# Neighbourhood attention: a new order of products, scores and copies, with the recurrence's input read during the projection

**Profile.** One profiled execution on the slowest core, in us unless ns is written; L12 is line 12 of the kernel. 1 busy time (PEld: TensorE's weight loads), 2 busy tenths in 40 slices (PEclk: granted clock), 3 DMA queues, 4 the chain that ended last, 5 costly groups with the idle time before them and its releaser, 6 DMA issues. The chain is left out here.

```text
span 4071.6 us, 52270 instructions
## 1 busy us (share of the span) xinstructions
PE 3694.0 (91%) x22354; PEld 2982.3 (73%) x22354; DVE 1764.8 (43%) x1935; ACT 1060.2 (26%) x1471; POOL 212.6 (5%) x120
## 2 busy tenths in 40 slices
PE   7999568989899999999998999468988989999998
PEld 5888446468777888888886888346477768888886
DVE  3112757566343332333326222757666243333334
ACT  2000421556234111111114100322465141111113
POOL 0000003012000000000000000003021000000000
PEclk8999779999999999999999999679999999999999
DMA  8423542021431111111113632442032211111111
GB/s 251 109 81 117 195 143 65 7 62 49 159 99 47 32 31 46 41 36 31 31 36 124 144 96 77 162 137 61 11 82 85 87 47 47 46 46 46 46 46 47
DMA packets 294248, 316.11 MB, mean 78 GB/s; under 512 B 42334, under 2 KB 261066, under 8 KB 293834
## 3 DMA queue, kind: packets, MB, share of 16 engines
q1 hardware_dynamic: 268458, 264.81, 21.9%
q0 software_dynamic: 6912, 30.15, 2.4%
q10 hardware_dynamic: 18720, 18.88, 1.4%
HBM read 241.62 MB, written 68.97 MB: 76 GB/s over the span
## 5 line engine op out<-in xcount | busy, mean ns | idle before, releaser
L566 PE MATMUL psum<-h_hi,lead_hi 128*128 128x512 f32 (+1 forms) x1432 | 392.5, 369 | 14.5 <-DVE h_lo L1090 8.4
L566 PE MATMUL psum<-h_lo,lead_hi 128*128 128x512 f32 (+1 forms) x1432 | 390.6, 368 | 0.0
L566 PE MATMUL psum<-h_hi,lead_lo 128*128 128x512 f32 (+1 forms) x1432 | 390.4, 368 | 0.0
L1213 DVE SCALAR_TENSOR_TENSOR y<-psum,mods,y 128x1024 f32<-128x1024 f32 (+1 forms) x264 | 260.4, 1014 | 249.6 <-PE psum L566 248.7
L566 PEld LDWEIGHTS psum<-h_hi,lead_hi 128*128 128x128 f32 x1432 | 251.4, 190 | 62.9 <-issue 10.5
L1178 ACT CAST f_whi<-lead_raw 128x1024 fp32r<-128x1024 f32 x44 | 46.3, 1053 | 941.7 <-PE psum L566 932.2
L566 PEld LDWEIGHTS psum<-h_lo,lead_hi 128*128 128x128 f32 x1432 | 251.3, 190 | 45.9
L566 PEld LDWEIGHTS psum<-h_hi,lead_lo 128*128 128x128 f32 x1432 | 250.8, 190 | 46.2
L566 PE MATMUL psum<-h_hi,w_hi 128*128 128x512 f32 (+1 forms) x856 | 229.3, 370 | 39.3 <-DVE w_lo L827 26.3
L716 DVE COPY lin_stage<-psum 128x1280 f32<-128x1280 f32 (+1 forms) x48 | 68.9, 1435 | 440.0 <-PE psum L566 440.0
L1226 DVE TENSOR_TENSOR f_hid<-f_silu,psum 128x1280 f32<-128x1280 f32 (+1 forms) x44 | 59.6, 1354 | 460.1 <-PE psum L566 335.5
(11 more groups left out here) (284 smaller groups left out, 6134.5 us busy)
## 6 DMA issues: line engine op xcount, KB each, us to landing
lead_raw<-in_w_ffn_in SPq DMA_DIRECT2D x88, 512.0 KB, 6.2
ada_w<-in_w_ada SPq DMA_DIRECT2D x30, 1024.0 KB, 11.4
lead_raw<-in_w_in SPq DMA_DIRECT2D x48, 512.0 KB, 5.3
proj_cm<-lin_stage POOLq DMA_DIRECT2D x38, 640.0 KB, 4.2
f_raw<-in_w_ffn_out SPq DMA_DIRECT2D x44, 512.0 KB, 3.8
ada_w<-in_w_ada ACTq DMA_DIRECT2D x18, 1024.0 KB, 6.0
na_qk<-proj_cm SPq DMA_DIRECT2D x48, 320.0 KB, 6.7
hg_pj<-proj_cm SPq DMA_DIRECT2D x20, 640.0 KB, 9.5
```

The costliest lines, as they stand in the source:

```text
L566: ins = nc.tensor.matmul(out[:, t0:t0 + tn], w, h[:, t0:t0 + tn], start=start and n == 0, stop=stop and n == 2)
L1213: ins = nc.vector.scalar_tensor_tensor(out=y[:, o, t0:t1], in0=sets(o + 1)[:, t0:t1], scalar=gate[:, o, m:m + 1], in1=y[:, o, t0:t1], op0= ...
```

**Timings so far.**

| what | us |
|---|---|
| median of 3 runs | 4077.9 (4077.05 to 4081.13) |
| profiled execution | 4073.3, span 4071.6 |
| TensorE busy over the span | 3694.0 (91%) |
| VectorE busy over the span | 1764.8 (43%) |
| ScalarE busy over the span | 1060.2 (26%) |
| 865 to 1070 (neighbourhood attention of layer 0 and its edges), of 205.00 | TensorE 177.46, VectorE 126.92, ScalarE 127.86, granted clock 0.95 |
| 2935 to 3130 (the same of layer 1), of 195.00 | TensorE 177.99, VectorE 131.52, ScalarE 120.95, granted clock 0.96 |
| 410 to 425 (start of HGRN of layer 0), of 15.00 | TensorE 0.00, ScalarE 10.28, DMA share 0.92 |

**Reference program.**

```python
for l in range(2):
    p = split(modulate(x) @ w_in[l])          # 3072 columns, 1280 of them for HGRN
    hg = hgrn2(silu(q), lb + (1 - lb) * sigmoid(f), i) * silu(g)   # chunks of 64 tokens, both directions
    gq = softmax(q k^T * 64**-0.5) v          # 6 heads
    # neighbourhood attention, 6 heads of 64, grid of 16 rows x 64 columns, window 8 x 16, plus all context keys
    na = softmax(concat(q k_window^T * 64**-0.5 + bias, q k_ctx^T * 64**-0.5)) concat(v_window, v_ctx)
    y = concat(hg, gq, na) @ w_out[l]
    x = layer_norm(...); x = layer_norm(... swiglu(x) ...)
```

**Change tried.** In neighbourhood attention the product of the group in front now stands directly behind each turn, and the scores of tile n+2 stand behind that product. The copy of a tile's first turned group stays on ScalarE; the copy of its second group moves to VectorE, at the end of VectorE's round n: inverse(n), negmax(n+2), result(n-1), copy of the second group of n. A new semaphore counts VectorE's copies.

A buffer of eight units (`Stream`) lives across stages. The projection reads HGRN's first eight units back into it from unit 16 on, and ScalarE applies Silu to the two query units there; `hgrn` itself reads only the two gate units. The same memory serves as the front's `x_cm` and as `y`.

```diff
@@ -312,6 +312,29 @@
         self.s_turned.done(1 if self.pieces else 0)
 
 
+class Stream:
+
+    BLOCKS = 8
+
+    def __init__(self, k, stack):
+        self.k = k
+        self.x = k.sb(stack, "stream", [P, KB, NT])
+        self.s_ld = [k.sem(f"hg_block_loaded{i}") for i in range(self.BLOCKS)]
+        self.s_q = k.sem("hg_queries_silu")
+
+    def load(self, sp, s_st):
+
+        for i in range(self.BLOCKS):
+            u = HG_COL // P + i
+            sp.wait_ge(s_st[u % 2].h, s_st[u % 2].at(16 * (u // 2 + 1)))
+            sp.dma_start(self.x[:, i], self.k.pj_dram[:, u]).then_inc(self.s_ld[i].h, 16)
+
+    def queries(self, act):
+        for blk in range(2):
+            act.wait_ge(self.s_ld[blk].h, self.s_ld[blk].at(16))
+            self.k.nc.scalar.activation(self.x[:, blk], self.x[:, blk], ACT.Silu).then_inc(self.s_q.h, 1)
+
+
 class Lead:
 
 
...
@@ -685,11 +708,19 @@
                 bias.spread(sp)
                 if widths:
                     for u in range(4, units):
+                        if u == MIDDLE:
+                            stream.load(sp, s_st)
                         load(u, u % 2, u // 2)
                 else:
-                    with sp.Fori(2, units // 2) as i:
+                    with sp.Fori(2, MIDDLE // 2) as i:
                         for s in range(2):
                             load(i * 2 + s, s, i)
+                    stream.load(sp, s_st)
+                    with sp.Fori(MIDDLE // 2, units // 2) as i:
+                        for s in range(2):
+                            load(i * 2 + s, s, i)
+                    for u in range(units // 2 * 2, units):
+                        load(u, u % 2, u // 2)
                 bias.store(sp)
 
             @block.scalar
...
@@ -699,6 +730,7 @@
                     act.wait_ge(s_mm.h, s_mm.at(1) + u)
                     nc.scalar.copy(w_hi[s][:], raw[:, s]).then_inc(s_hi.h, 1)
                 in_turn(act, units, hi, 1)
+                stream.queries(act)
 
             @block.vector
             def _(dve):
...
@@ -1368,6 +1400,8 @@
         groups += [(n, keys[i:i + 4]) for i in range(0, len(keys), 4)]
     n_g = len(groups)
     of_tile = [[x for x in range(n_g) if groups[x][0] == n] for n in range(N)]
+    first_copy = [x for n in range(N) for x in of_tile[n][:1]]
+    later_copy = [x for n in range(N) for x in of_tile[n][1:]]
     biased = [sum(tiles[i % n_t][3] is not None for i in range(n + 1)) for n in range(N)]
 
     def width(t):
...
@@ -1407,6 +1441,12 @@
         def y_banks(b):
             return (k.set_a, k.set_b)[b % 2][:, 0:tokens]
         low = slice(HD, P)
+
+        def copied(e, x):
+            if x in first_copy:
+                e.wait_ge(s_pt.h, s_pt.at(first_copy.index(x) + 1))
+            else:
+                e.wait_ge(s_ptd.h, s_ptd.at(later_copy.index(x) + 1))
         with nc.Block() as block:
             @block.sync
             def _(sp):
...
@@ -1466,7 +1506,7 @@
                     if x == of_tile[n][0]:
                         pe.wait_ge(s_p.h, s_p.at(n + 1))
                     if x >= 2:
-                        pe.wait_ge(s_pt.h, s_pt.at(x - 1))
+                        copied(pe, x - 2)
                     for i, (col, rows, _) in enumerate(keys):
                         ins = nc.tensor.transpose(turned(x)[0:rows, i * P:(i + 1) * P], pr[:, n % 2, col:col + rows], k.ident[:])
                     ins.then_inc(s_t.h, 1)
...
@@ -1476,7 +1516,7 @@
                     h = n // n_t
                     if x == of_tile[n][0] and n >= 2:
                         pe.wait_ge(s_o.h, s_o.at(n - 1))
-                    pe.wait_ge(s_pt.h, s_pt.at(x + 1))
+                    copied(pe, x)
                     for i, (_, rows, tile) in enumerate(keys):
                         ins = nc.tensor.matmul(out(n), pt[0:rows, x % 2, i * P:(i + 1) * P], v6[0:rows, tile, h * HD:(h + 1) * HD],
                                                start=x == of_tile[n][0] and i == 0, stop=x == of_tile[n][-1] and i == len(keys) - 1)
...
@@ -1492,10 +1532,10 @@
                 for x in range(n_g):
                     n = groups[x][0]
                     turn(x)
+                    if x:
+                        product(x - 1)
                     if x == of_tile[n][0] and n + 2 < N:
                         scores(n + 2)
-                    if x:
-                        product(x - 1)
                 product(n_g - 1)
                 for b in range(3):
                     if b == 2:
...
@@ -1540,8 +1580,6 @@
                     copy(xs[0])
                     if n + 1 < N:
                         probs(n + 1)
-                    for x in xs[1:]:
-                        copy(x)
                     if n % n_t == 1 and n // n_t + 1 < HEADS:
                         stage(n // n_t + 1)
                 act.wait_ge(s_yt.h, s_yt.at(2))
...
@@ -1562,6 +1600,14 @@
                     if n >= 2:
                         dve.wait_ge(s_p.h, s_p.at(n - 1))
                     nc.vector.tensor_reduce(nb[:, n % 2:n % 2 + 1], score(n)[:, 0:width(t)], axis=AX.X, op=ALU.max, negate=True).then_inc(s_nb.h, 1)
+
+                def copy(x):
+                    dve.wait_ge(s_t.h, s_t.at(x + 1))
+                    if x >= 2:
+                        dve.wait_ge(s_pv.h, s_pv.at(x - 1))
+                    for c0, c1, rows in spans(groups[x][1]):
+                        ins = nc.vector.tensor_copy(pt[0:rows, x % 2, c0:c1], turned(x)[0:rows, c0:c1])
+                    ins.then_inc(s_ptd.h, 1)
 
                 def inverse(n):
                     dve.wait_ge(s_p.h, s_p.at(n + 1))
...
@@ -1587,6 +1633,8 @@
                         negmax(n + 2)
                     if n:
                         result(n - 1)
+                    for x in of_tile[n][1:]:
+                        copy(x)
                 result(N - 1)
                 for b in (0, 2):
                     dve.wait_ge(s_yt.h, s_yt.at(b + 1))
...
@@ -2245,7 +2295,8 @@
     groups = ([4] if ctx else []) + [1, 2, 0, 3]
     with ExitStack() as st:
         sem = k.stage_sems(st)
-        pj = k.sb(st, "hg_pj", [P, 10, NT])
+        pj = stream.x
+        gates = k.sb(st, "hg_gates", [P, 2, NT])
         uk = k.sb(st, "key_use", [P, 2, N])[:]
         ok = k.sb(st, "key_other", [P, N])[:]
         uq = k.sb(st, "query_use", [P, 2, N])[:]
...
@@ -2327,8 +2379,8 @@
         with nc.Block() as block:
             @block.sync
             def _(sp):
-                for i in (0, 1, 2, 3, 4, 5, 6, 7, 8, 9):
-                    sp.dma_start(pj[:, i], k.pj_dram[:, HG_COL // P + i]).then_inc(s_ld[i].h, 16)
+                for i in range(2):
+                    sp.dma_start(gates[:, i], k.pj_dram[:, HG_COL // P + 8 + i]).then_inc(s_ld[8 + i].h, 16)
                 sp.dma_start(levels[:], k.a["c_levels"].rearrange("d p n -> p d n")).then_inc(s_mk.h, 16)
                 for u in range(n_m):
                     mod.load(sp, u)
...
@@ -2344,9 +2396,6 @@
 
             @block.scalar
             def _(act):
-                for blk in range(2):
-                    after(act, s_ld[blk], 16)
-                    nc.scalar.activation(pj[:, blk], pj[:, blk], ACT.Silu).then_inc(s_q.h, 1)
                 for i in range(4):
                     d, blk = divmod(i, 2)
                     after(act, s_ld[2 + i], 16)
...
@@ -2382,7 +2431,7 @@
                         mod.copy(act, u)
                 for blk in range(2):
                     after(act, s_ld[8 + blk], 16)
-                    nc.scalar.activation(pj[:, 8 + blk], pj[:, 8 + blk], ACT.Silu).then_inc(s_sg.h, 1)
+                    nc.scalar.activation(gates[:, blk], gates[:, blk], ACT.Silu).then_inc(s_sg.h, 1)
                 for t in range(0, TT, 2):
                     after(act, s_kt, t + 1)
                     nc.scalar.copy(kdt[:, :, t], k.psum[:, 4 + t % 3].rearrange("p (d c) -> p d c", d=2)).then_inc(s_ka.h, 1)
...
@@ -2724,29 +2771,35 @@
 def build(nc, a, out):
     with ExitStack() as top:
         k = Kernel(nc, top, a, out)
+        home = ExitStack()
+        stream = Stream(k, home)
         with ExitStack() as st:
             h_hi = k.sb(st, "h_hi", [P, KB, NT], F32R)
             h_lo = k.sb(st, "h_lo", [P, KB, NT], F32R)
             lead = Lead(k, st)
-            front(k, h_hi, h_lo, [(0, 0, 2)], lead.of_linear(0, h_hi, h_lo))
-            project_in(k, 0, h_hi, h_lo, lead)
+            front(k, h_hi, h_lo, [(0, 0, 2)], lead.of_linear(0, h_hi, h_lo), stream.x)
+            project_in(k, 0, h_hi, h_lo, lead, stream)
         for l in range(DEPTH):
             ctx = l < DEPTH - 1
             tokens = NT if ctx else SEQ
+            hgrn(k, l, ctx, MOD_PARTS[l]["hgrn"], stream)
+            home.close()
             mix(k, l, ctx, MOD_PARTS[l])
+            stream = Stream(k, home)
+            y = stream.x
             with ExitStack() as st:
                 h_hi = k.sb(st, "h_hi", [P, KB, NT], F32R)
                 h_lo = k.sb(st, "h_lo", [P, KB, NT], F32R)
```

(35 more changed lines are left out.)

**Predicted.** Neighbourhood attention was taken to be bound by TensorE's list before the change. Layer 1 at +48 us, layer 0 at +40 and the earlier recurrence at -14 gave net about +74 us: 4152 us, range 4115 to 4190.

**Effect.** New time over old: 1.0228, so slower.

The kernel after takes 4171.37 us (4167.29 to 4174.29, 4 runs) against 4077.48 (4072.09 to 4081.13, 4 runs): ratio 1.0228, 95% interval 1.0213 to 1.0242, or 93.9 us more. The profiled execution has a span of 4165.6 us, 94.0 more than before.

What follows compares the result with a forecast made beforehand.

Steps and rivals of the forecast that it cites:

- a chain that closes within one tile: Neighbourhood attention: scores, bias, maximum, result, copy and product run in series within one tile, 1.0 us over 3.03 per tile.
- The size of the chain: Neighbourhood attention: +48 us over 48 rounds of layer 1, +40 us over 36 rounds of layer 0.
- the product of three key blocks: TensorE's product of a wide tile's second group in neighbourhood attention: about 0.6 us.
- the wide round: Neighbourhood attention, tiles with a third key block: the series from scores to scores takes about 4.3 us.
- the narrow round: Neighbourhood attention: with shorter bias, maximum and scores and no second piece, the series takes about 3.7 us.
- The escape of rounds that meet a context tile: Layer 0's neighbourhood attention: these rounds do not grow; six per head, 36 in all, grow by about 1.1 us each.
- The recurrence that starts earlier: Start of the recurrence: units and Silu already there, some 7 us less per layer, -14 us in all.
- The strongest way to the other side: Neighbourhood attention: TensorE's remaining work covers VectorE's chain, loop below 3.03 us, kernel about 4064 us; chance of faster 0.07.

**Why the prediction was right.**

**The cause.** The kernel after is slower because two moves that cost little or nothing alone close a chain together. TensorE's scores of tile n+3 stand behind the product of the second group of tile n; that product needs VectorE's copy of the group; the copy stands behind the maximum of tile n+2 in VectorE's list; and that maximum needs the scores of n+2. So in the rounds of layer 1, and in six of the ten rounds of a head in layer 0, scores, bias, maximum, result, copy and product run one after the other: 4.61 us in a wide round of layer 1 (832 keys, and three key blocks in the second group), 4.17 on average. Before, TensorE's own list had set 3.03: it was busy 136.90 of the 140.00 us from 2985 to 3125, and in the kernel after 151.77 of the 190.00 us from 3025 to 3215. The kernel before took 4077.48 us. With the second groups' copies put back on ScalarE alone the kernel took 4067.69; with the scores alone put back ahead of the product 4060.81; and with nothing moved but the copy, from behind VectorE's maximum to ahead of it, 4070.81, against 4171.37 with the whole change. With both parts in neighbourhood attention undone, and the early reads kept, it took 4063.02. The pair therefore costs 108.4 us (4171.37 less 4063.02), of which the maxima show 105.5: the time from the first to the last, both layers summed.

**The forecast of a chain that closes within one tile** held: the direction, and the order of its links, are those of the timeline after. VectorE takes its instructions in the order of its list: the copy starts only behind the result (3068.66, then 3068.86) though its input, the turned group, was ready long before, as the turn ran from 3066.72 to 3067.21 in the same round. The Trainium skill says so too ("Perfetto Trace Analysis", the section on the per-instruction lifecycle, which calls VectorE's and ScalarE's queues strict FIFO); these rows agree for VectorE.

**The size of the chain was too small**: 88 us were forecast for both layers, and the maxima show 105.8. Two terms fell short, so nothing cancelled. The first is the product of three key blocks. It was put at 0.6 us, from a row of the weight loads for two blocks (0.54); from its start to the scores behind it a wide round took 0.96 (3069.51 to 3070.47), where a product of two blocks took 0.47 (3061.47 to 3061.94). The kernel before already showed both lengths, three blocks (six matmuls) and two (four):

```profile
883.35 0.92 PE L1481 MATMUL psum<-na_v,na_pt 128*128 128x64 f32 x6
...
957.09 0.56 PE L1481 MATMUL psum<-na_v,na_pt 128*128 128x64 f32 x4
```

That makes the wide round 4.61 us and not 4.3; the narrow round (768 keys, two blocks) was right, 3.7 forecast and 3.72 measured (bias at 3051.56 and 3055.28). The second is TensorE's clock, which the sum put at nothing. From the second head on, rounds at the same place in a head are alike within 0.03 us where the clock stayed at 1.00; the rounds that met the low clock took 8.1 us more in sum in layer 0 and 1.7 in layer 1. So an estimate from the starts of the maxima is 10 us for the clock and 96 for the chain itself.

**The escape of rounds that meet a context tile**, which have a short or no VectorE chain, held: six rounds of each head of layer 0 were forecast to grow by about 1.1 us, and at full clock six grew, by 0.98 to 1.34 us, while the other four of the ten changed by -0.46 to +0.45. One that escaped: a bias at 939.47 is followed by the next at 942.09, 2.62 us later.

**The recurrence that starts earlier** was forecast at 14 us. With both parts in neighbourhood attention undone 14.6 us of gain are left, and the first sigmoid moved by 7.2 and 7.1 us against the projection's last copy.

**The strongest way to the other side**, that TensorE's remaining work would cover the chain, fell: in the wide round TensorE stood idle 1.02 us for the copy, as the scores that could fill the wait are the very work that stands behind it. That way, forecast at about 4064 us, is what the kernel takes when the scores stand ahead: 4060.81.

**Splitting copies over two engines.** The Trainium skill ("TensorEngine Tiling (Array Packing)", section PSUM Bottleneck) advises to use both ScalarE and VectorE to empty PSUM. Here the split alone gave 4060.81 us against 4063.02 without it, with intervals that overlap (0.9935 to 0.9969 and 0.9946 to 0.9974 of the kernel before), so no gain is shown. ScalarE wasn't what bound the stage (busy 99.24 us of 140.00 in layer 1 before, TensorE 136.90). With the product ahead of the scores, the copy's place in VectorE's list decided 100.6 us.

**What to carry to other kernels.**

When work moves to an engine with spare time, don't ask how busy that engine is but what stands ahead of the work in its list, and what waits for its output; follow the arrows from one tile to the next, and if they come back to their start within one tile, add up the links: where that sum is longer than the busiest engine's own work, it is the new time per tile. Two changes that each cost little can close such a loop together, so a merged change has to be read as a whole. Here the place alone was the cure: the short copy that others wait for went ahead of the long maximum.

**What the runs showed of the hardware that was not expected.**

**TensorE's clock fell in the loop with short gaps.** Before, the granted clock was 1.00 in every stretch of 10 us from 880 to 1040. After, it is below that in nine of the 21 from 870 to 1080, which hold layer 0's tiles. One fall in layer 1, busy time by stretch (us, PE, PEld, DVE, ACT, POOL, granted clock, DMA share, GB/s):

```profile
3075.00:3077.00 2.00, 2.00 (x11) 1.75 (x10) 0.57 (x1) 0.00 (x0) 0.00 (x0) 0.62 0.03 8
3077.00:3078.00 1.00, 1.00 (x7) 1.00 (x6) 0.97 (x2) 0.00 (x0) 0.00 (x0) 0.50 0.00 0
3078.00:3079.00 1.00, 1.00 (x7) 1.00 (x8) 0.91 (x5) 0.00 (x0) 0.00 (x0) 0.55 0.00 0
3079.00:3080.00 1.00, 1.00 (x10) 0.86 (x8) 0.00 (x0) 0.70 (x2) 0.00 (x0) 1.00 0.00 0
```

The clock stands at 0.50, its 1.2 GHz level, and goes back to 1.00, its 2.4 GHz level. Ahead of the fall TensorE had idled about 1 us in each round. A product of eight matmuls (four key blocks) takes 1.80 us in there and 1.00 after it:

```profile
3076.83 1.80 PE L1521 MATMUL psum<-na_v,na_pt 128*128 128x64 f32 x8
...
3081.09 1.00 PE L1521 MATMUL psum<-na_v,na_pt 128*128 128x64 f32 x8
```

The missing clock of the affected 10 us stretches sums to 17.0 us in layer 0 (seven at 0.83, one at 0.82, one at 0.67) and 5.1 in layer 1 (three at 0.83); so at most 22 of the 108 us are the clock's. Comparing like rounds, as above, gives about 10. The falls went with the gaps: with the copy ahead of the maximum TensorE waited 4.1 us in sum in layer 1 (39.9 in the kernel after), and the same work ran at 1.00 from 870 to 1035 and from 2985 to 3115. The Trainium skill ("TensorE: Matmul & The Clock Gate", section on PSUM-queue depth-cycling) describes, for another kernel, short idle spells between groups of matmuls that make the clock swing between its two levels; this trace agrees, with gaps of about 1 us per round. Yet in layer 1 the clock stayed at 1.00 in 17 of the 20 stretches from 3025 to 3225, with gaps of the same kind; what decides between them no run shows.

**GpSimd's mask addition was shorter where it came earlier.** The same 128x384 addition at the start of the recurrence took 7.75 us in layer 0 before, and 1.06 after, where it starts at 417.59 instead of 430.20 (in layer 1 8.03 and 0.99; spans on GpSimd are rough in the profile):

```profile
417.59 1.06 POOL L2395 TENSOR_TENSOR level_mask<-levels 128x384 f32<-128x384 f32 x1 [12.01 <-DMA levels<-in_c_levels]
417.71 1.29 DVE L2474 TENSOR_SCALAR key_use<-key_use,omlb 128x640 f32<-128x640 f32 x1
```

VectorE's operation beside it took 1.29 us where its neighbours of the same shape take 0.55. With both parts in neighbourhood attention undone and only the early reads kept, the addition took 1.00 us in both layers, so its length goes with the early reads. That the two engines stood in each other's way is an inference from these rows; no run tested it.

**Open.** The new order with the copies on ScalarE has maxima over 168.2 and 145.3 us, 7.0 more in sum than with both undone (163.9 and 142.6); the medians are 4067.69 us (4064.90 to 4072.74, 8 runs) and 4063.02 (4059.53 to 4067.21, 5 runs), and their intervals against the kernel before overlap. In the traces most rounds of layer 1 are 0.05 to 0.06 us longer with the order alone, one in a head 0.46, and one 0.46 shorter. So the order alone may cost a few microseconds; by what, was not settled.
